# First-block matmuls finished token tile by token tile, with per-tile norm chains and two float32 slots

### What is the reference?

```python
def rmsnorm(x, g):
    return x * lax.rsqrt(jnp.mean(x * x, axis=-1, keepdims=True) + EPS) * g

# first block; mod = silu(c) @ w_ada + b_ada gives sh1, sc1, g1, sh2, sc2, g2
h = rmsnorm(x, norm_gains[0]) * (1.0 + sc1) + sh1
y = token_mixer(h, w_in, w_out, sinks, bias_hb)        # attention, ends in ... @ w_out
x = x + g1 * rmsnorm(y, norm_gains[1])
h = rmsnorm(x, norm_gains[2]) * (1.0 + sc2) + sh2
y = jnp.square(jax.nn.relu(h @ w1 + b1)) @ w2 + b2     # d_ff = 4096
x = x + g2 * rmsnorm(y, norm_gains[3])
# second block (the mixing): z = rms_norm(x, norm_mix_g) @ w_in_2, two branches, w_out_2,
# then 16 experts (16 x 3 weight matrices of 1024 x 2048), float32
```

### Which lines change?

The first two w_out slots go to PSUM banks 4 and 5 and no longer wait for the gains; the last two slots of w_out and of w2 are computed for token tile 0 first, then tile 1. Squares are taken over halves of a tile's columns, and square, root, gain, sum and norm are issued one tile after the other on each engine. b2 is put into the four PSUM banks by one-row matmuls (`seed_b2`) ahead of w2's accumulation, in place of a VectorE addition after it. The first slot of w1 (`G_MLP`) and the first of the mixing (`G_MIX2`) are not split: `raw_channels` multiplies them in float32, one token tile at a time, and the gate matmul is done by token tile too. The residue of the first split w_out slots is issued earlier, and a GpSimd gain multiplication moves to VectorE. The core of the diff:

```diff
-SPLIT = [g for g in range(PRELUDE) if g >= G_WIN and not G_ADA12 <= g < G_WOUT]
+RAW = (G_MLP, G_MIX2)
+SPLIT = [g for g in range(PRELUDE) if g >= G_WIN and not G_ADA12 <= g < G_WOUT and g not in RAW]
 BY_POOL = [g for g in SPLIT if G_MIX2 <= g < G_UP]
 BY_DVE = [g for g in SPLIT if g not in BY_POOL]
 
...
+            def raw_channels(g, bank, t):
+
+                for m in range(2):
+                    for k in range(KD):
+                        mm = nc.tensor.matmul(PS[:, bank, m * S + t * P:m * S + (t + 1) * P],
+                                              k8(g)[:, k, m * P:(m + 1) * P], hT[:, k, t * P:(t + 1) * P],
+                                              start=(k == 0), stop=(k == KD - 1))
+                return mm
+
...
+
+            def wout(i, t):
+
+                bank = 4 + t if i < 2 else t
+                w = parts(G_WOUT + i, KD)
+                return tokens_out(PS[:, bank, 256 * (i % 2):256 * (i % 2 + 1)], w, slice(0, 256), t)
+
+            for i in range(2):
+                wout(i, 0)
+                wout(i, 1).then_inc(slots_used, 1)
             pe.wait_ge(modcol_set, 3)
+            wout(2, 0)
+            wout(3, 0).then_inc(wout_first, 1)
+            wout(2, 1).then_inc(slots_used, 1)
+            wout(3, 1).then_inc(slots_used, 1)
+
+            def seed_b2(t):
+
+                for c in range(2):
+                    nc.tensor.matmul(PS[:, 4 + 2 * t + c, :], ones[0:1, :], b2bc[0:1, 512 * c:512 * (c + 1)], start=True,
+                                     stop=False, skip_group_check=True)
+
+            turn_tile(T2, work, 2, 0)
             pe.wait_ge(g_ready, 4)
-            for i in range(N_WOUT):
-                tokens_still(G_WOUT + i, i)
-
-
-            turn_tiles(T2, work, 4)
+            seed_b2(1)
+            pe.wait_ge(placed[0], 2 * T2 + 1)
+            pe.wait_ge(placed[1], 2 * T2 + 1)
+            arrived(pe, G_MLP)
+            raw_channels(G_MLP, 0, 0)
+            turn_tile(T2, work, 2, 1)
+            pe.wait_ge(placed[0], 2 * T2 + 2)
+            pe.wait_ge(placed[1], 2 * T2 + 2)
+            raw_channels(G_MLP, 0, 1).then_inc(slots_used, 1)
+            seed_b2(0)
             pe.wait_ge(act_split, 2 * T2 + 2)
+            def mlp_out(i, t, c):
+
+                pe.wait_ge(ff_split, i + 1)
+                w = parts(g_w2(i), 2)
+                for a in range(2):
+                    mm = product(PS[:, 4 + 2 * t + c, :], [x[:, a, 512 * c:512 * (c + 1)] for x in w],
+                                 [fR[:, part, 2 * (i % MLP_HALF) + a, t * P:(t + 1) * P] for part in range(2)],
+                                 "tokens", False, i == N_W2 - 1 and a == 1, onto=True)
+                return mm
+
             for half in range(2):
                 these = range(half * MLP_HALF, (half + 1) * MLP_HALF)
                 for i in these:
                     if i >= 4:
                         pe.wait_ge(w1_relu, 2 * (i - 3))
-                    weights_still(g_w1(i), i % 4)
+                    if g_w1(i) not in RAW:
+                        weights_still(g_w1(i), i % 4)
                 for i in these:
-                    pe.wait_ge(ff_split, i + 1)
-                    w = parts(g_w2(i), 2)
-                    for a in range(2):
+                    if i < N_W2 - 2:
                         for t in range(NT):
                             for c in range(2):
-                                mm = product(PS[:, 4 + 2 * t + c, :], [x[:, a, 512 * c:512 * (c + 1)] for x in w],
-                                             [fR[:, part, 2 * (i % MLP_HALF) + a, t * P:(t + 1) * P] for part in range(2)],
-                                             "tokens", i == 0 and a == 0, i == N_W2 - 1 and a == 1)
-                    mm.then_inc(slots_used, 1)
-
-
-            turn_tiles(T3, work, 0)
+                                mm = mlp_out(i, t, c)
+                        mm.then_inc(slots_used, 1)
+            for t, c in ((0, 0), (0, 1), (1, 0)):
+                mlp_out(N_W2 - 2, t, c)
+                mlp_out(N_W2 - 1, t, c).then_inc(w2_done, 1)
+            mlp_out(N_W2 - 2, 1, 1).then_inc(slots_used, 1)
+            mlp_out(N_W2 - 1, 1, 1).then_inc(slots_used, 1)
+
+
+            for t in range(NT):
+                turn_tile(T3, work, 0, t)
+                pe.wait_ge(wg_set, 4)
+                pe.wait_ge(placed[0], 2 * T3 + t + 1)
+                pe.wait_ge(placed[1], 2 * T3 + t + 1)
+                for k in range(KD):
+                    mm = nc.tensor.matmul(PS[0:100, 4, t * P:(t + 1) * P], wg[:, k, :], hT[:, k, t * P:(t + 1) * P],
+                                          start=(k == 0), stop=(k == KD - 1))
+                if t == NT - 1:
+                    mm.then_inc(gate_rows, 1)
+                arrived(pe, G_MIX2)
+                mm = raw_channels(G_MIX2, 0, t)
+            mm.then_inc(slots_used, 1)
             pe.wait_ge(act_split, 2 * T3 + 2)
-            pe.wait_ge(wg_set, 4)
-            for k in range(KD):
-                mm = nc.tensor.matmul(PS[0:100, 4, 0:S], wg[:, k, :], hT[:, k, :], start=(k == 0), stop=(k == KD - 1))
-            mm.then_inc(gate_rows, 1)
             for i in range(N_MIX2):
                 if i >= 4:
                     pe.wait_ge(mix_out[i % 2], (i - 4) // 2 + 1)
+                if G_MIX2 + i in RAW:
+                    continue
                 if i in (4, 5, 10, 11, 12, 13):
                     tokens_still(G_MIX2 + i, i % 4)
                 else:
...
+            for i in range(2):
+                residue_slot(dve, V, G_WOUT + i)
...
+            residue_slot(dve, V, G_WOUT + 3)
+
+            first = slice(0, 512)
+            dve.wait_ge(half_squared, 2)
+            V.tensor_tensor(ybuf[:, :, first], PS[:, 4:6, :], G1[:, first].unsqueeze(1).to_broadcast([P, NT, 512]), ALU.mult)\
+                .then_inc(y1_gained, 1)
+
+            def first_sum(t):
+
+                dve.wait_ge(squared, root_of(POST1, t))
+                V.tensor_tensor(ybuf[:, t, 512:D], PS[:, t, :], G1[:, 512:D], ALU.mult).then_inc(y1_gained, 1)
+                r = factor(POST1, t)
+                dve.wait_ge(y1_gained, t + 2)
+                V.scalar_tensor_tensor(xres[:, t, :], ybuf[:, t, :], r, xres[:, t, :], ALU.mult, ALU.add).then_inc(x1_set, 1)
+
             shift2 = modcol[:, 1, 2:4, :].rearrange("p j q -> p (j q)")
-            place(T2, 4, hT, lambda k: fold[:, 1, k:k + 1], lambda k: shift2[:, k:k + 1])
-            residue_act(T2, hT)
+            t2_place = lambda t: place_tile(T2, 2, hT, lambda k: fold[:, 1, k:k + 1], lambda k: shift2[:, k:k + 1], t)
+            first_sum(0)
+            norm_tile(N2, 0)
+            first_sum(1)
+            t2_place(0)
+            norm_tile(N2, 1)
+            residue_tile(T2, hT, 0)
             residue_slot(dve, V, G_MLP + 1)
...
+            def second_sum(t):
+
+                for c in range(2):
+                    half = slice(512 * c, 512 * (c + 1))
+                    if c == 0:
+                        dve.wait_ge(half_squared, NT + t + 1)
+                    else:
+                        dve.wait_ge(squared, root_of(POST2, t))
+                    V.tensor_tensor(work[:, t, half], PS[:, 4 + 2 * t + c, :], G2[:, half], ALU.mult).then_inc(y2_gained, 1)
+                r = factor(POST2, t)
+                dve.wait_ge(y2_gained, 2 * t + 2)
+                V.scalar_tensor_tensor(xres[:, t, :], work[:, t, :], r, xres[:, t, :], ALU.mult, ALU.add).then_inc(x2_set, 1)
+
+            second_sum(0)
+            norm_tile(N3, 0)
+            second_sum(1)
+            place_tile(T3, 0, hT, mix_gain, None, 0)
+            norm_tile(N3, 1)
+            residue_tile(T3, hT, 0)
+            place_tile(T3, 0, hT, mix_gain, None, 1)
+            residue_tile(T3, hT, 1)
 
 
             R = rows2[0:36, :, :]
...
+            def half_square(n, t, src):
+
+                at = 2 * (n == POST2)
+                N.activation((work if n == POST1 else ybuf)[:, t, 0:512], src, ACT.Square, accum_out=half_sq[:, t, at:at + 1]).then_inc(half_squared, 1)
+                act.wait_ge(half_squared, at + t + 1)
+                N.activation(half_sq[:, t, at + 1:at + 2], half_sq[:, t, at:at + 1], ACT.Identity, scale=1.0 / D,
+                             bias=eps[:, :]).then_inc(half_biased, 1)
+
+            def root_rest(n, t, src):
+
+                at = 2 * (n == POST2)
+                N.activation((work if n == POST1 else ybuf)[:, t, 512:D], src, ACT.Square, accum_out=stats[:, n, t:t + 1]).then_inc(squared, 1)
+                act.wait_ge(half_biased, at + t + 1)
+                act.wait_ge(squared, root_of(n, t))
+                N.activation(stats[:, n, 2 + t:3 + t], stats[:, n, t:t + 1], ACT.Sqrt, scale=1.0 / D,
+                             bias=half_sq[:, t, at + 1:at + 2]).then_inc(root_set, 1)
 
             def expect(function):
...
+            mix_gain = lambda k: colB[:, B_NMIX + k:B_NMIX + k + 1]
+            act.wait_ge(w2_done, 1)
+            half_square(POST2, 0, PS[:, 4, :])
```

(170 more changed lines are left out.)

6 lines of the change are left out of this document (1 added, 5 removed).

### Where does the old version spend its time?

How to read it: one execution, slowest core, us unless ns; L and a number is a source line. 1 busy time by engine, 2 the same in 40 slices (tenths; PEclk the granted TensorE clock), 3 DMA queues, 4 the chain that set the end, 5 groups by cost and what they waited for, 6 DMA issues and landing times.

```text
span 1591.3 us, 16832 instructions
## 1 busy us (share of the span) xinstructions
PE 1137.8 (71%) x7362; PEld 669.2 (42%) x7362; DVE 432.5 (27%) x759; ACT 323.5 (20%) x548; POOL 133.1 (8%) x81
## 2 busy tenths in 40 slices
PE   3998799997889868776567566667555657556655
PEld 1974798996888868621113111113111113111111
DVE  2457555555496865400000000000000000000001
ACT  3335344443444444300000000000000000000001
POOL 0010000002676410100000000000000000000000
PEclk7999899998999989887888877788878688877778
DMA  9878445654354316789999999999999999999996
GB/s 365 274 281 296 132 135 191 194 184 144 106 159 133 133 43 249 317 352 425 430 434 426 430 434 428 428 434 428 428 432 432 425 434 430 425 433 432 425 434 267
DMA packets 91508, 516.43 MB, mean 325 GB/s; under 512 B 6847, under 2 KB 63658, under 8 KB 71978
## 3 DMA queue, kind: packets, MB, share of 16 engines
q1 hardware_dynamic: 86400, 508.57, 79.2%
q10 hardware_dynamic: 4106, 4.57, 0.9%
q0 software_dynamic: 928, 2.20, 0.4%
HBM read 514.12 MB, written 1.07 MB: 324 GB/s over the span
## 4 chain that ended last, share of the span: by engine, by line
DMA 49%; PE 38%; DVE 8%; ACT 2%; issue 1%; POOL 0%; ACTq 0%; SPq 0%; DVEq 0%; POOLq 0%
DMA expert_ring<-in_w_up_e 20%; DMA expert_ring<-in_w_down_e 17%; DMA expert_ring<-in_w_gate_e 11%; PE PS L484 8%; PE PS L485 8%; PE PS L486 8%; PE PS L826 5%; PE PS L851 2%; DVE arena L1108 2%; PE PS L478 2%; PE PS L801 1%; DMA ring<-in_w_ada 1%; PE PS L539 1%; DVE arena L1104 1%; ACT hT L1430 1%
## 5 line engine op out<-in xcount | busy, mean ns | idle before, releaser
L826 PE MATMUL PS<-expert_ring,xeT 128*32 128x512 f32 x2048 | 341.9, 830 | 247.6 <-DMA expert_ring<-in_w_up_e 126.4
L826 PEld LDWEIGHTS PS<-expert_ring,xeT 128*32 128x32 f32 x2048 | 78.8, 145 | 510.6 <-issue 215.4
L1356 DVE TENSOR_TENSOR expert_rows<-expert_rows,PS 128x512 f32<-128x512 f32 x16 | 11.0, 688 | 819.9 <-PE PS L826 819.9
L484 PE MATMUL PS<-hR,wR 128*128 128x256 f32 x680 | 198.9, 293 | 25.7 <-DVE wR L354 16.4
L485 PE MATMUL PS<-hR,wR 128*128 128x256 f32 x680 | 196.8, 289 | 0.0
L486 PE MATMUL PS<-hR,wR 128*128 128x256 f32 x680 | 196.7, 289 | 0.0
L346 ACT ACTIVATE wR<-ring 128x1024 fp32r<-128x1024 f32 (+2 forms) x150 | 150.3, 1051 | 226.5 <-PE PS L486 226.5
L851 PE MATMUL PS<-expert_ring,expert_rows 128*32 128x512 f32 x1024 | 143.8, 698 | 69.6 <-DMA expert_ring<-in_w_down_e 61.1
L354 DVE TENSOR_TENSOR wR<-ring,wR 128x1024 fp32r<-128x1024 f32 x106 | 124.9, 1222 | 105.2 <-ACT wR L346 105.2
L484 PEld LDWEIGHTS PS<-hR,wR 128*128 128x128 f32 x680 | 135.3, 199 | 28.2 <-issue 22.6
L485 PEld LDWEIGHTS PS<-hR,wR 128*128 128x128 f32 x680 | 135.3, 199 | 0.1
(11 more groups left out here) (249 smaller groups left out, 1126.3 us busy)
## 6 DMA issues: line engine op xcount, KB each, us to landing
expert_ring<-in_w_gate_e SPq DMA_DIRECT2D x32, 4096.0 KB, 43.4
expert_ring<-in_w_up_e SPq DMA_DIRECT2D x32, 4096.0 KB, 43.4
expert_ring<-in_w_down_e SPq DMA_DIRECT2D x64, 2048.0 KB, 43.9
ring<-in_w SPq DMA_DIRECT2D x32, 1024.0 KB, 5.3
ring<-in_w_in SPq DMA_DIRECT2D x31, 1024.0 KB, 5.3
ring<-in_w_ada SPq DMA_DIRECT2D x24, 1024.0 KB, 7.5
ring<-in_w_out SPq DMA_DIRECT2D x8, 1024.0 KB, 7.7
arena<-bias_scratch POOLq DMA_DIRECT2D x16, 128.0 KB, 6.2
```

The source lines that it names most:

```text
L484: nc.tensor.matmul(o, first[0], second[0], start=start, stop=False)
L826: mm = nc.tensor.matmul(PS[32 * j:32 * j + 32, kind // 2, :], xeT[:, e // GROUP % 2, k, own], w[:, 512 * j:512 * (j + 1)], start=(k == 0), ...
```

### How fast was the old version?

| what | value |
|---|---|
| median of 3 runs (lowest to highest) | 1590.94 us (1588.96 to 1596.25) |
| the profiled execution's own time | 1593.18 us |
| its span in the profile | 1591.3 us |
| TensorE, VectorE, ScalarE, GpSimd busy | 1137.8, 432.5, 323.5, 133.1 us |
| chain that ended last, by engine | DMA 49%, TensorE 38%, VectorE 8%, ScalarE 2% |
| DMA share, first ten 39.8 us slices, in tenths | 9 8 7 8 4 4 5 6 5 4 |
| DMA share, last 23 slices, in tenths | 9 (the very last 6), 425 to 434 GB/s in most |

### Faster or slower?

Faster: a run takes 1.0% less time than it did.

| kernel | median us (runs) | ratio to the kernel before, 95% interval |
|---|---|---|
| before | 1591.07 (4) | |
| changed | 1575.28 (4) | 0.9896 [0.9879, 0.9913] |
| changed, timed again later | 1571.95 (5) | 0.9877 [0.9861, 0.9893] |

The change takes 1.0 to 1.2% off. The two profiled executions have spans of 1591.3 and 1573.5 us, 17.8 us apart.

What follows compares the result with a forecast made beforehand. TensorE paces up to the mixing, expert-weight transfers set the end, so idle time saved in the first block moves it one for one. Terms of 6, 2 to 4 and 9 us gave about 17 us off: 1574 us, 8 in 10 within 1565 to 1584.

Steps and rivals of the forecast that it cites:

- Lead into w_out: Ahead of w_out: the first two slots need neither the gains nor their banks, so TensorE starts sooner; 6 us off.
- Between w_out and w1: Last w_out slot to first w1 matmul: tile 0 ends about 5.4 us earlier, less float32 and seeding costs; net 2 to 4 us off.
- Inside w2: Within w2's slots: the prediction gave no term for a wait or loss there.
- tile 0 now ends 24 matmuls of 512 columns, 5 us, earlier: At w2's end: finishing tile 0 first frees its chain 5 us sooner, part of the 9 us counted before the mixing.
- Between w2 and the mixing: From w2's last matmul into the mixing: tile 0 earlier, bias addition out of the chain, tile 1's chain hidden; 9 us off.
- The forces on the other side: Low clock in float32 products, tile 0 held behind tile 1's sum, GpSimd's late residues; all three would end at 1600 us.
- The low clock: Counter-force: the float32 products run at the low clock throughout; no separate size given.
- tile 1's sum: Counter-force between w2 and the mixing: VectorE's order holds tile 0 back behind this sum; no separate size given.
- GpSimd's late residues: Counter-force at the mixing: GpSimd starts its residues later and paces the first mixing slots; no separate size given.

### Why was the prediction right in its sum and wrong in its terms?

**The main cause.** TensorE's idle time and its half-clock stretches in the first block ended sooner, and as the expert transfers behind it start from there, the end moved with them. The largest part is the start of w_out: with w_out made to wait for the gains again, the kernel took 1585.8 us, 0.9951 of the kernel before, where the changed kernel had 0.9896 and 0.9877. A part of that difference may come from lower clocks ahead of w_out; within the trace, counted from the attention's end, it is 9.6 us at the end of w_out. Forecast 1574 us, measured 1575.28 and 1571.95. The terms of 6, 2 to 4 and 9 us add to 17 to 19, and the forecast took 17. In the stretches they came to 8.3, 4.9 and 9.5 us, and a loss of 4.5 us was not foreseen: that they cancelled to within 2 us is luck.

**Lead into w_out: forecast 6 us, measured 8.3 against the kernel before.** That the first slots need not wait for the gains was right as a mechanism, and the size was off. The lead itself is 7.6 us (the first matmul came 10.9 us after the attention's last VectorE operation, and 3.3 in the changed kernel). Left out was the clock: behind the longer idle time w_out started at 0.50 of full clock, and took 25.1 us in the kernel before against 24.4. With the wait alone put back into the changed kernel it took 26.4 us, so the two came to 9.6 us there.

**Between w_out and w1: forecast 2 to 4 us, measured 4.9.** The chain of tile 0 ran beneath tile 1's matmuls as said. The float32 products were priced from a slow stretch, up to 10.4 us a slot; the two halves took 5.47 and 3.81 us, 9.3 together. Of the 4.9 us, 3.9 hang on them: without float32 products this stretch took 21.8 us in place of 17.9 (22.8 before). Working by tile without them gave 1 us here: the split of the activations and the seeding of b2 then stand in the way. A part of the 3.9 us is clock, as without float32 products TensorE was granted 0.50 from 185 to 195 us and the seeding took 3.77 us in place of 1.91.

**Inside w2: forecast nothing, measured a loss of 4.5 us. This is the step that failed.** The forecast that "tile 0 now ends 24 matmuls of 512 columns, 5 us, earlier" took the two last slots as ready. Only two split slots fit into the buffers for split weights. The last one's rounding starts when the third last is used up, and rounding and residue take 3.5 us (358.71 to 362.23), while by tile the last slot is needed after 6 matmuls, 1.4 us. TensorE waited 2.4 us and then worked some 3.5 us at half clock. With the order changed so that the last slot was needed 6 matmuls later, the wait was 1.0 us, the clock did not fall, and w2 was complete 3.2 us sooner.

**Between w2 and the mixing: forecast 9 us, measured 9.5 in the stretch, 3 to 6 in the kernel.** From w2's end to the first mixing slot's end were 29.5 us before and 20.0 after. (The prediction read the first mixing slot's end as 13 us behind the gate's start; it is 11.0, 413.24 less 402.24.) But with all of this stretch put back, wait and seedings gone too, the kernel took only 1579.4 us (0.9915), and at the first mixing slot's end its trace was 3.4 us behind. So this part, forecast as the largest, keeps about a third of its 9.5 us in the trace; the rest pays for the wait, the clock and the seedings.

**The forces on the other side.** The prediction named three that could eat the gains. The low clock did hold in part of the float32 products (0.65 in the window from 380 to 385 us). Tile 0 did wait for tile 1's sum: 2.9 us ahead of the gate matmul. GpSimd's late residues hardly paced TensorE (0.2 us of waits up to 420 us); they slowed VectorE. The gains of this stretch, 9.5 us, were measured with all three in force.

The terms add to 1.2 (ahead of the change) + 7.6 + 0.7 + 4.9 - 4.5 + 9.5 - 1.6 = 17.8 us. What takes the last 1.6 us, behind the first mixing slot, was not tested. Two executions of the same changed kernel differ there by 2.8 us (from the first mixing slot's end to the first expert load 183.5 and 180.7 us), so it may be no effect at all.

### What carries over to other kernels?

Finishing the last blocks by output tile calls for all their operands at once: count the split or prefetch buffers first, and order the work so that the last block is needed as late as possible while the first tile still ends at the same place. Where a stall brings the clock down, its price is its length and the slower matmuls behind it: in w2 2.4 us and about 1.8 us more. A wait of 1.0 us at the same place cost its length alone. Slower arithmetic that needs no preparation can pay when it fills a wait: here the split slot would have taken 5.7 us and the float32 one 7.6 at full clock, and the float32 slots still gained 5 to 7 us together.

### What did the runs show of the hardware?

- The clock's fall after a short wait. TensorE waited 2.4 us in w2 and within a few matmuls each took 0.43 us in place of 0.23; the granted clock from 360 to 365 us was 0.80 in the changed kernel's first trace and 0.76 in its second. All five traces that have the 2.4 us wait show such a fall (0.66 to 0.82 in a window at or right behind it). A wait of 1.0 us at the same place, in the one trace that has it, left the clock at 1.00. That the clock falls after idleness and returns with work is also what the Trainium skill says ("TensorE: Matmul & The Clock Gate", What's actually happening), and its two levels, 1.2 and 2.4 GHz, agree with the 0.43 and 0.23 us.
- VectorE beside GpSimd. The same 128x1024 residue took 3.96 us when it was started while GpSimd split a weight slot (4.67 us for two pieces) and 1.23 us otherwise. In the kernel before, a scaled sum took 3.05 us beside GpSimd's gain multiplication and 1.28 alone:

```profile
386.01 1.22 DVE L1070 TENSOR_TENSOR work<-ybuf,arena 128x1024 f32<-128x1024 f32 x1
386.17 3.25 POOL L1688 TENSOR_TENSOR work<-ybuf,arena 128x1024 f32<-128x1024 f32 x1 [2.23 <-DVE ybuf L1067]
387.45 3.05 DVE L1029 SCALAR_TENSOR_TENSOR xres<-work,stats,xres 128x1024 f32<-128x1024 f32 x1
390.61 1.28 DVE L1029 SCALAR_TENSOR_TENSOR xres<-work,stats,xres 128x1024 f32<-128x1024 f32 x1
```

  These traces point to the order of the starts. The multiplication at 386.01 was under way when GpSimd started, and it took 1.22 us. The two slowed operations were started while GpSimd worked, and both ended 1.1 us after GpSimd's end (390.50 against 389.42; 381.07 against 379.98), which is as if they had waited for it and not shared with it. The Trainium skill ("GPSIMD Engine Reference", Specifications) puts this down to a shared interface to SBUF where a VectorE instruction has two SBUF inputs; both of these have two, and the traces agree. A one-input multiplication also took 2.15 us beside a GpSimd memset and 0.75 alone; the same section names two-port modes as a second case, and which mode it ran in no trace here shows.
- In the changed kernel's second trace the slow residue is on the chain (3.96 us from 380.64 us), in the first it is hidden behind float32 products at the low clock: a faster TensorE there meets the next wait and gains little (243.0 us against 243.6 up to the first mixing slot's end, counted from the attention's last VectorE operation).
